# A gate row loaded over SyncE's queue, evictions ahead of norm work, six token buffers and split weights in the last outputs

## The chip, the cores and the metric

The kernel runs on all eight NeuronCores of one Trainium2 chip, one program on each, with no exchange between cores. Each core serves one request of latent tokens and two of context tokens. The metric is the device time of the slowest core in microseconds, as the median of the runs. A core has five engines that run their own instruction streams and meet in semaphores: TensorE (PE), VectorE (DVE), ScalarE (ACT), GpSimd (POOL) and SyncE (SP). SP issues transfers and computes nothing. POOL also issues transfers, among them all those that change the type on the way.

## The reference

Two layers work on 2560 tokens per core (2048 latent, 512 context) of width 1024. What matters here is how each layer ends:

```
m_s = concatenate([o_a * silu(g_a), merge_heads(o_b) * silu(g_b)]) @ w_out_even   # layer 0
x   = x + gate * m                 # gate: one row of 1024 per kind of token
h   = rmsnorm(x) * (1 + scale) + shift                                            # input of layer 1
xb, g = split(h @ w_in_odd, 2)     # conv, bidirectional RG-LRU, silu gate
m_s = ((outs[0] + outs[1]) * silu(g)) @ w_out_odd                                 # layer 1
x   = x + gate * m
y   = rmsnorm(x) * final_gain
```

Layer 0 has an HGRN2 recurrence and a neighbourhood attention as its mixer; its context keys and values are outputs too (`o_k`, `o_v`).

## The kernel before

The program has the stages `pre`, `hgrn`, `attn`, `out` for layer 0, `rg`, `out` for layer 1. Every engine has its own hand-ordered program, and there is no barrier between `attn`, the first `out`, `rg` and the second `out`. The order of work is what the code of each engine writes down, and semaphores do the rest. `q.wait_ge(*sg["x"].at(key))` waits until event `key` of semaphore `x` has happened.

**End of the attention.** `attn` runs 52 steps. DVE, from step 45 on, multiplies one block of 128 rows of `w_out_e` per step by the latent gate row (`gated`, L1521 to L1524), which needs the gate row in `L.gates[0]` and the block in `L.raw[k]`. Both come in over POOL's queue. POOL issues, in this order: a 1 MB block of `w_in_e`, the four transfers of `load_bare` (the same weights as bf16, not gated, for the context tokens), `load_wout` for blocks 0 to 3, `load_gate`, `load_wout` for blocks 4 to 7, and later `w_in_o`. The gate row is 1024 numbers in a scratch tensor `gscr`, copied to all 128 partitions (512 KB). ACT copies the context keys and values from PSUM to two staging tiles (`("N", w, i)`, L1154), and SP stores them as `o_k` and `o_v`; the third copy waits until the first store has landed, the fourth for the second, and so on. The same ACT queue holds the exponentials of the attention.

**Output stages.** `out` walks over 20 tiles of 128 tokens in the order 16 to 19 (context), then 0 to 15 (latent). In the text a tile's number j is its place in this order. PE makes each tile with 16 matmuls (L904); its banks hold two tiles in layer 0 and four in layer 1, so tile j needs the sum of tile j-2 or j-4. DVE adds the product to the token tile (`add`, L1307; context tiles are multiplied by the gate row first, four operations in place of two), ACT squares and sums a row (`rms`, L987, L989), DVE scales (`scale`). In layer 0 the scaled tile is transposed by PE (L628), and for each group of four tiles ACT and DVE bring the transposes out of PSUM (`turned`: L997 on ACT, L1312 on DVE). PE's next group of transposes needs both of these evictions. In layer 1 `scale` makes the final rows.

Tokens come in pairs of tiles, 1 MB each, into three buffers. SP's queue runs through the pairs: store pair n when its rows are ready, wait until that store has landed, load pair n+3 into the same buffer, go on to pair n+1.

**Before the last stage.** In `rg` DVE and ACT carry eight channel blocks c. `v(c, d)` is the last reader of the convolved input `xc`, `y(c)` makes the block's output (`rg_y`), and the last block's output is made in two parts, `rg_y (7, 0)` for the context tokens and `(7, 1)` for the others. The context weights of the last stage lie where `xc[0]` and the head of `u[0][0]` were.

## Time and profile before

| what | value |
|---|---|
| median of three runs | 1344.78 us (1342.72 to 1349.61) |
| the profiled execution, its own time | 1351.3 us |
| its span, first to last instruction of the slowest core (core 4) | 1349.8 us |
| spans of the eight cores | 1320.5 to 1349.8 us |
| PE, DVE, ACT busy over the span | 922.9, 896.4, 862.4 us |
| granted PE clock, mean of core 4 | 0.878 |

All times in the text are of core 4 unless said otherwise, in microseconds from the start of its span. In a timeline row the columns are the start, the duration, engine and line, operation, output<-input, how many were merged, and in brackets how long the engine had been idle and what ended that. In a row of the waits they are who waited for whom, the total, how often, and the longest. In a row of the transfers they are output<-input, the issuing queue, count, size of one and the time from issue to landing (a median where there are several). In a row of stretches they are the stretch, its length, the busy time of PE, PE weight loads, DVE, ACT and POOL with instructions, the granted PE clock, the busy share of the transfer engines and GB/s. In the chain they are start, duration and what ran. A granted clock of 1.00 is TensorE's level of 2.4 GHz, 0.50 that of 1.2 GHz.

### The profile page before, as it was taken

The numbers are of one execution on the slowest core, as the hardware profiler recorded it, in microseconds if no ns is written. First come the engines' busy times: TensorE is split into PE (matmuls) and PEld (weight loads), VectorE is DVE, ScalarE is ACT, GpSimd is POOL, SyncE is SP. The second block draws the span as 40 slices with busy tenths as digits, with TensorE's granted clock in tenths as the row PEclk, the third lists the DMA queues.
The fourth block names the chain that finished last, engine by engine and source line by source line (L and its number), as shares of the span: only waits on it lengthen the run. The fifth ranks groups of instructions, "written<-read, shape, count | busy, mean of one in ns | idle before, by whom it ended". The sixth has DMA issues, their size and how long they took to land.

```text
span 1349.8 us, 20310 instructions; the slowest of 8 cores (1320.5 to 1349.8 us)
## 1 busy us (share of the span) xinstructions
PE 922.9 (68%) x6481; PEld 445.9 (33%) x6481; DVE 896.4 (66%) x1401; ACT 862.4 (64%) x1254; POOL 133.9 (10%) x139
## 2 busy tenths in 40 slices
PE   1359967676775678887898378976755557641892
PEld 1234433333342334443444233432222222210341
DVE  2446768888788514454454266655998889888955
ACT  4577779698886714554656343447878887795322
POOL 0100101001010151030000210001022220110000
PEclk9999989798897889998999788998877788776896
DMA  8950122104012195677120988661222211008676
GB/s 286 238 114 5 18 23 25 20 1 44 2 18 23 14 148 52 79 103 84 44 33 1 180 172 224 206 193 16 20 20 20 20 10 10 5 1 201 221 211 225
DMA packets 114136, 112.36 MB, mean 83 GB/s; under 512 B 69040, under 2 KB 91760, under 8 KB 113520
## 3 DMA queue, kind: packets, MB, share of 16 engines
q0 software_dynamic: 81728, 34.61, 22.8%
q1 hardware_dynamic: 32304, 76.44, 18.3%
q8 instruction: 55, 0.90, 0.3%
q14 instruction: 49, 0.40, 0.1%
HBM read 116.77 MB, written 24.15 MB: 104 GB/s over the span
## 4 chain that ended last, share of the span: by engine, by line
PE 30%; DVE 23%; DMA 16%; issue 16%; ACT 12%; POOLq 1%; POOL 1%; DVEq 1%; SPq 1%; ACTq 0%
DVE phase L1315 10%; PE psum L800 8%; PE psum L616 6%; DVE phase L1307 6%; PE psum L904 5%; DMA y_all<-phase 4%; DVE phase L1318 3%; DMA phase<-w_mod 3%; PE psum L668 3%; DMA phase<-w_out_o 2%; DMA phase<-gscr 2%; DMA phase<-xall 2%; ACT phase L1098 2%; DVE persist L1307 1%; ACT persist L997 1%
## 5 line engine op out<-in xcount | busy, mean ns | idle before, releaser
L616 PE MATMUL psum<-persist 128*128 128x512 bf16 x1280 | 325.9, 408 | 125.8 <-ACT phase L1258 93.9
L1307 DVE TENSOR_TENSOR phase<-psum,phase 128x512 f32<-128x512 f32 (+4 forms) x220 | 148.5, 695 | 152.3 <-ACT phase L1181 54.3
L616 PEld LDWEIGHTS psum<-persist 128*128 128x128 bf16 x1280 | 128.7, 104 | 300.9 <-issue 183.2
L800 PE MATMUL psum<-persist 128*128 128x512 bf16 x640 | 152.1, 386 | 28.9 <-POOLq L1935 11.4
L904 PE MATMUL psum<-phase,persist 128*128 128x512 bf16 x640 | 146.1, 387 | 13.6 <-DMA phase<-w_out_o 9.9
L987 ACT ACTIVATE phase<-phase 128x1024 bf16<-128x1024 f32 x60 | 63.3, 1055 | 128.3 <-DVE phase L1307 119.5
L1315 DVE SCALAR_TENSOR_TENSOR phase<-phase,psum 128x128 f32<-128x128 f32 x304 | 105.2, 346 | 38.1 <-PE psum L704 7.2
L1315 DVE SCALAR_TENSOR_TENSOR phase<-psum,persist,phase 128x256 bf16<-128x256 f32 (+4 forms) x131 | 107.2, 863 | 12.7 <-ACT phase L1064 4.0
L1163 ACT ACTIVATE phase<-phase 128x768 bf16<-128x768 f32 (+1 forms) x64 | 50.3, 791 | 92.7 <-DVE phase L1307 90.4
L1315 DVE SCALAR_TENSOR_TENSOR phase<-phase 128x512 bf16<-128x512 f32 (+3 forms) x84 | 96.8, 1183 | 16.8 <-ACT phase L1250 12.2
L1307 DVE TENSOR_TENSOR phase<-phase 128x2560 f32<-128x2560 f32 (+6 forms) x61 | 81.4, 1346 | 28.7 <-ACT phase L1273 26.6
L1098 ACT ACTIVATE phase<-phase 128x128 bf16<-128x128 f32 x304 | 94.0, 393 | 0.2
L800 PEld LDWEIGHTS psum<-persist 128*128 128x128 bf16 x640 | 59.5, 99 | 102.9 <-issue 42.8
L904 PEld LDWEIGHTS psum<-phase,persist 128*128 128x128 bf16 x640 | 62.8, 100 | 88.7 <-issue 20.9
L1246 ACT ACTIVATE phase<-psum,persist 128x1024 f32<-128x1024 f32 x64 | 68.7, 1116 | 21.9 <-PE psum L944 21.9
L1809 POOL DMA_DIRECT2D persist<-w_in_e x35 | 31.3, 907 | 514.8 <-PE psum L616 286.8
L1318 DVE TENSOR_TENSOR_SCAN phase<-phase 128x528 f32<-128x528 f32 (+2 forms) x80 | 68.4, 901 | 14.8 <-ACT phase L1051 14.8
L1318 DVE TENSOR_TENSOR_SCAN phase<-phase,persist 128x2048 f32<-128x2048 f32 x16 | 71.7, 4484 | 1.7
L944 PE MATMUL psum<-phase 128*128 128x512 bf16 x160 | 49.5, 424 | 11.1 <-DVE phase L1315 4.6
L1911 POOL CAST phase<-phase 128x512 bf16<-128x512 f32 (+1 forms) x15 | 32.9, 2196 | 228.9 <-DVE phase L1315 228.9
L628 PE MATMUL psum<-persist,phase 128*128 128x128 bf16 x320 | 31.6, 266 | 31.2 <-ACT persist L997 16.7
L1166 ACT ACTIVATE phase<-psum 128x1024 bf16<-128x1024 f32 x40 | 38.7, 1021 | 14.5 <-PE psum L815 14.1
(146 smaller groups left out, 1398.3 us busy)
## 6 DMA issues: line engine op xcount, KB each, us to landing
phase<-xall SPq DMA_DIRECT2D x20, 1024.0 KB, 13.3
xres<-phase SPq DMA_DIRECT2D x10, 1024.0 KB, 8.9
phase<-xres SPq DMA_DIRECT2D x10, 1024.0 KB, 6.6
y_all<-phase SPq DMA_DIRECT2D x10, 1024.0 KB, 8.6
phase<-w_mod SPq DMA_DIRECT2D x8, 1024.0 KB, 16.9
persist<-w_in_e POOLq DMA_DIRECT2D x32, 256.0 KB, 10.3
persist<-w_mod POOLq DMA_DIRECT2D x11, 512.0 KB, 8.5
phase<-pm SPq DMA_DIRECT2D x4, 1280.0 KB, 8.7
```

What stands on the lines that cost most here:

```text
L616: ins = pe.matmul(out, lhsT=w[:, k, c0:c0 + n], rhs=rhs_of(k), start=k == 0, stop=k == 7)
L668: ins = pe.matmul(bk, lhsT=hT_all[:, k, i * 128:(i + 1) * 128], rhs=w[:, k, :], start=k == 0, stop=k == 7)
L800: ins = pe.matmul(bk, lhsT=w[:, k, c0:c0 + 128], rhs=hT_all[:, k, t0:t0 + 512], start=k == 0, stop=k == 7)
L904: ins = pe.matmul(out_bank(l, i, half), lhsT=yT_all[:, k, 128 * i:128 * (i + 1)], rhs=L.woutg[c][:, k, 512 * half:512 * (half + 1)], start ...
L944: pe.matmul(bk[:, 512 * h:512 * (h + 1)], lhsT=L.gw[c % 2][:, 2 * d + gt, :], rhs=L.xcb[:, RG_BLOCKS[b]], start=True, stop=True).then_inc( ...
L987: act.activation(out=junk, in_=xt, func=AF.Square, accum_out=ssq).then_inc(*sg["ssq"].up((p, i)))
L1098: act.activation(out=dst, in_=src, func=AF.Identity, scale=L.dec[si][d][:, n:n + 1]).then_inc(*sg["hg_M"].up((si, h, d, j)))
L1163: act.activation(out=L.P[hh][n % 2][:, 0:w], in_=L.sb[hh][:, 0:w], func=AF.Exp).then_inc(*sg["at_p"].up((n, hh)))
L1246: act.activation(out=(a, u)[gt][:, 1024 * h:1024 * (h + 1)], in_=rg_pair(rg_turn("G", c, 5 * d + i)), func=AF.Tanh, scale=0.5, bias=gbh[:, ...
L1307: return dve.tensor_tensor(out=out, in0=in0, in1=in1, op=op)
L1315: return dve.scalar_tensor_tensor(out=out, in0=in0, scalar=s, in1=in1, op0=op0, op1=op1)
L1318: return dve.tensor_tensor_scan(out=out, data0=d0, data1=d1, initial=initial, op0=ALU.mult, op1=ALU.add)
```

## The change

There are four edits. The gate row of layer 0's latent tokens is issued by SP, ahead of the stores of `o_k`, and no longer by POOL between blocks 3 and 4 of the output weights. In layer 0's output stage `turned` stands before `rms` on ACT and before `scale` on DVE. The last stage has six token buffers for three; pairs 3, 4 and 5 are loaded as soon as `rg_y (7, 1)` is there, and only pairs 6 to 9 wait for a store. The first two of the four transfers of ungated bf16 weights of the last stage are issued after `rg_v (6, 1)`, the other two after `rg_y (6)` as before.

```diff
@@ lay
-            L.xin = [... for name in ("xc1", "a1", "u01")]
+            L.xin = [... for name in ("xc1", "a1", "u01", "u10", "u11", "a0")]
@@
+    OUT_DEPTH = [3, 6]
+    XIN = ["xin0", "xin1", "xin2", "xraw0", "xraw1", "xraw2"]
+    XST = ["xst0", "xst1", "xst2", "wraw0", "wraw1", "wraw2"]
...
-        return OUT_PAIRS[l].index(jp) % 3
+        return OUT_PAIRS[l].index(jp) % OUT_DEPTH[l]
@@ act out
             for j, i in enumerate(OUT_TILES[l]):
+                if l == 0 and j >= 5 and j % 4 == 1:
+                    turned(p, 1, OUT_TILES[0][j - 5] // 4)
                 q.wait_ge(*sg["out_res"].at((p, i, 1)))
                 rms(p, i, out_x(L, l, i), L.junk, L.stats[:, 2 * i:2 * i + 1])
-                if l == 0 and j >= 5 and j % 4 == 1:
-                    turned(p, 1, OUT_TILES[0][j - 5] // 4)
@@ dve out
                 add(i)
+                if l == 0 and j >= 5 and j % 4 == 1:
+                    turned(p, 1, tiles[j - 5] // 4)
                 if j >= 1:
                     scale(tiles[j - 1])
-                if l == 0 and j >= 5 and j % 4 == 1:
-                    turned(p, 1, tiles[j - 5] // 4)
@@ pool attn
-            q.wait_ge(*sg["at_pv"].at((at_step(3, "P", 0), 1)))
-            q.wait_ge(*sg["at_x"].at(("V", 3, 3)))
-            for slot in range(2):
-                q.wait_ge(*sg[f"gate_out{slot}"].at(AT_GATES[2 + slot]))
-            load_gate(pool, 0, 0, "gate_t0")
@@ pool rg
+            q.wait_ge(*sg["rg_v"].at((6, 1)))
+            load_bare(pool, 1, 0, 4)
             q.wait_ge(*sg["rg_y"].at(6))
-            load_bare(pool, 1)
+            load_bare(pool, 1, 4, 8)
@@ sp attn, after table(3)
+            q.wait_ge(*sg["at_pv"].at((at_step(3, "P", 0), 1)))
+            q.wait_ge(*sg["at_x"].at(("V", 3, 3)))
+            for slot in range(2):
+                q.wait_ge(*sg[f"gate_out{slot}"].at(AT_GATES[2 + slot]))
+            load_gate(sp, 0, 0, "gate_t0")
@@ sp out
-                if n >= 3:
-                    q.wait_ge(*sg[f"xst{n % 3}"].at((l, pairs[n - 3])))
+                if n >= depth:
+                    q.wait_ge(*sg[XST[n % depth]].at((l, pairs[n - depth])))
...
                 load(2)
+                q.wait_ge(*sg["rg_y"].at((7, 1)))
+                for n in (3, 4, 5):
+                    load(n)
...
-                if n + 3 < 10:
-                    load(n + 3)
+                if n + depth < 10:
+                    load(n + depth)
```

On POOL, at the end of its program, before the change (`CAST` is the bf16 copy of `xc` for block 7, `w_out_o` the ungated weights):

```order
L1898 DMA phase<-gw 128x4x128
L1911 CAST phase<-phase 128x512 [waits rg_xc,rg_gtmm]
L1911 CAST phase<-phase 128x2048 [waits rg_xc]
L606 DMA phase<-w_out_o 128x2x1024 [waits rg_y]
L606 DMA phase<-w_out_o 128x2x1024 x3
```

and with it:

```order
L1897 DMA phase<-gw 128x4x128
L1910 CAST phase<-phase 128x512 [waits rg_xc,rg_gtmm]
L1910 CAST phase<-phase 128x2048 [waits rg_xc]
L610 DMA phase<-w_out_o 128x2x1024 [waits rg_v]
L610 DMA phase<-w_out_o 128x2x1024
L610 DMA phase<-w_out_o 128x2x1024 [waits rg_y]
L610 DMA phase<-w_out_o 128x2x1024
```

Two of the four transfers no longer stand behind the wait for `rg_y`; they come right behind the cast.

On SP, from the loads ahead of the last stage to the third store, before (`xres` are the tokens, `y_all` the results, `xst` a landed store):

```order
L2039 DMA phase<-xres 128x2x1024 [waits rg_v,rg_xcb]
L2051 DMA phase<-rows 128x1024 [waits rg_y]
L2039 DMA phase<-xres 128x2x1024 [waits rg_mul] x2
L2057 DMA o_rg<-phase 32x128 [waits rg_last]
L2063 DMA y_all<-phase 128x2x1024 [waits y_rows]
L2039 DMA phase<-xres 128x2x1024 [waits xst0]
L2063 DMA y_all<-phase 128x2x1024 [waits y_rows]
L2039 DMA phase<-xres 128x2x1024 [waits xst1]
```

and with the change, to the end:

```order
L2045 DMA phase<-xres 128x2x1024 [waits rg_mul] x2
L2045 DMA phase<-xres 128x2x1024 [waits rg_y]
L2045 DMA phase<-xres 128x2x1024 x2
L2066 DMA o_rg<-phase 32x128 [waits rg_last]
L2072 DMA y_all<-phase 128x2x1024 [waits y_rows]
L2045 DMA phase<-xres 128x2x1024 [waits xst0]
...
L2045 DMA phase<-xres 128x2x1024 [waits wraw0]
L2072 DMA y_all<-phase 128x2x1024 [waits y_rows] x6
```

Three loads moved ahead of the first store, four are left between stores, and the last six stores have no load and no wait for a landing between them.

On ACT in layer 0's output stage, tiles j = 4 to 6, before:

```order
L987 ACTIVATE phase<-phase 128x1024 [waits out_res]
L989 ACTIVATE phase<-phase 128x1 [waits ssq]
L987 ACTIVATE phase<-phase 128x1024 [waits out_res]
L989 ACTIVATE phase<-phase 128x1 [waits ssq]
L997 ACTIVATE persist<-psum,persist 128x512 [waits xnT,Amod]
L997 ACTIVATE persist<-psum,persist 128x512 x3
L987 ACTIVATE phase<-phase 128x1024 [waits out_res]
```

and with the change:

```order
L991 ACTIVATE phase<-phase 128x1024 [waits out_res]
L993 ACTIVATE phase<-phase 128x1 [waits ssq]
L1001 ACTIVATE persist<-psum,persist 128x512 [waits xnT,Amod]
L1001 ACTIVATE persist<-psum,persist 128x512 x3
L991 ACTIVATE phase<-phase 128x1024 [waits out_res]
L993 ACTIVATE phase<-phase 128x1 [waits ssq]
```

The four evictions of a group now stand ahead of the square of the tile beside them; DVE's do the same against its scaling.

## Rows read from the trace of the kernel before

**Rows 1.** Stretches: the last stage of core 4.

```profile
1220.00:1350.00 130.00, 71.31 (x321) 31.67 (x321) 89.25 (x111) 40.47 (x71) 2.81 (x4) 0.79 0.74 223
```

**Rows 2.** The chain that ended last, 1215 to 1350.

```profile
1276.45 6.12 DMA y_all<-phase
...
1283.09 9.47 DMA y_all<-phase
...
1341.18 0.69 DVE phase L1307
```

**Rows 3.** Waits, 1243 to 1350.

```profile
DVE phase L1307 <- DMA phase<-xres: 25.4, 6, 5.1
```

**Rows 4.** DVE's timeline at attention's step 45: the first gated block.

```profile
778.90 1.23 DVE L1307 TENSOR_TENSOR phase<-persist,phase 128x1024 bf16<-128x1024 f32 x1 [24.00 <-DMA phase<-gscr]
```

**Rows 5.** ACT's timeline, 771 to 788: third and fourth copy, exponentials between.

```profile
771.82 0.60 ACT L1154 ACTIVATE phase<-psum 128x512 f32<-128x512 f32 x1 [11.71 <-DMA o_k<-phase]
784.46 1.71 ACT L1163 ACTIVATE phase<-phase 128x768 bf16<-128x768 f32 x2 [12.04 <-DVE phase L1307]
786.67 0.60 ACT L1154 ACTIVATE phase<-psum 128x512 f32<-128x512 f32 x1 [0.51 <-DMA o_k<-phase]
```

**Rows 6.** Transfers of the whole span: token loads, gate row on POOL's queue.

```profile
phase<-xres SPq DMA_DIRECT2D x10, 1024.0 KB, 6.6
...
phase<-gscr POOLq DMA_DIRECT2D x1, 512.0 KB, 30.1
```

**Rows 7.** Transfers issued in 799 to 800: the context gate row, on SP's queue.

```profile
phase<-gscr SPq DMA_DIRECT2D x1, 512.0 KB, 5.4
```

**Rows 8.** Transfers issued in 746 to 747: last bare weights, output block 0.

```profile
persist<-w_out_e POOLq DMA_DIRECT2D x1, 512.0 KB, 23.1
```

**Rows 9.** Transfer issued at 756.4: the second o_k (the first went at 753.3).

```profile
o_k<-phase SPq DMA_DIRECT2D x1, 256.0 KB, 30.1
```

**Rows 10.** PE's timeline: transposes of V, the event that the gate row waits for.

```profile
742.78 0.62 PE L774 MATMUL psum<-persist,phase 128*128 128x128 bf16 x8
```

**Rows 11.** Waits, 802 to 905: layer 0's output stage.

```profile
DVE phase L1307 <- DMA phase<-xall: 13.8, 6, 3.5
...
PE psum L628 <- ACT persist L997: 5.5, 4, 1.4
```

**Rows 12.** DVE's timeline: tile 18, and second half of tile 19, layer 0.

```profile
890.73 1.29 DVE L1307 TENSOR_TENSOR phase<-psum,phase 128x512 f32<-128x512 f32 x2 [2.49 <-DMA phase<-xall]
...
894.06 0.69 DVE L1307 TENSOR_TENSOR phase<-psum,phase 128x512 f32<-128x512 f32 x1 [0.51 <-PE psum L904]
```

**Rows 13.** POOL's timeline from 1186: cast of block 7, ungated weights.

```profile
1186.30 4.35 POOL L1911 CAST phase<-phase 128x2048 bf16<-128x2048 f32 x1 [6.48 <-DVE phase L1315]
1220.97 2.81 POOL L606 DMA_DIRECT2D phase<-w_out_o  x4 [30.32 <-DVE persist L1307]
```

**Rows 14.** Ungated weights by issue: first of four; first and second together.

```profile
phase<-w_out_o POOLq DMA_DIRECT2D x1, 512.0 KB, 13.2
...
phase<-w_out_o POOLq DMA_DIRECT2D x2, 512.0 KB, 16.7
```

**Rows 15.** PE's timeline from 1218.

```profile
1243.60 0.37 PE L885 MATMUL psum<-persist 128*32 128x128 f32 x1 [24.84 <-DVE persist L1737]
1253.90 63.87 PE L904 MATMUL psum<-phase,persist 128*128 128x512 bf16 x288 [9.93 <-DMA phase<-w_out_o]
```

**Rows 16.** DVE's timeline from 1244: rg_y (7, 0), gated weights, tiles 2, 3, 4.

```profile
1244.31 0.69 DVE L1307 TENSOR_TENSOR persist<-phase 128x512 bf16<-128x512 f32 x1 [0.17 <-DVE phase L1307]
...
1249.52 9.17 DVE L1307 TENSOR_TENSOR phase<-persist 128x1024 bf16<-128x1024 f32 x8
...
1265.90 1.28 DVE L1307 TENSOR_TENSOR phase<-psum,persist 128x512 f32<-128x512 f32 x2
...
1273.64 1.28 DVE L1307 TENSOR_TENSOR phase<-psum,phase 128x512 f32<-128x512 f32 x2
```

**Rows 17.** Core 7, a stretch of the last stage.

```profile
1275.00:1290.00 15.00, 15.00 (x72) 6.81 (x70) 7.66 (x12) 4.05 (x9) 0.00 (x0) 1.00 0.77 229
```

More of the change, by code:

```diff
@@ L263, in lay @@
             L.fg = at("xc0", 1024, 4096)
-            L.xin = [at(name, 2048).rearrange("p (j n) -> p j n", j=2) for name in ("xc1", "a1", "u01")]
+            L.xin = [at(name, 2048).rearrange("p (j n) -> p j n", j=2) for name in ("xc1", "a1", "u01", "u10", "u11", "a0")]
             L.junk = at("xc1", 512, 2048).bitcast(BF16)
@@ L600, in load_wout, with load_bare @@
         e.dma_start(out=lays[plan.index(("out", l))].raw[k], in_=src[k * 128:(k + 1) * 128, :]).then_inc(*out_loaded(l, k).up((l, k), 16))
-    def load_bare(e, l):
-        for k in range(0, 8, 2):
+    def load_bare(e, l, k0=0, k1=8):
+        for k in range(k0, k1, 2):
             src = (w_out_e, w_out_o)[l][k * 128:(k + 2) * 128, :].rearrange("(k p) n -> p k n", p=128)
@@ L1623, in add @@
             def add(i):
-                q.wait_ge(*sg[f"xin{out_slot(l, i // 2)}"].at((p, i // 2)))
+                q.wait_ge(*sg[XIN[out_slot(l, i // 2)]].at((p, i // 2)))
                 xt = out_x(L, l, i)
@@ L2027, in out @@
             dst = xres if l == 0 else y_all
-            pairs = OUT_PAIRS[l]
+            pairs, depth = OUT_PAIRS[l], OUT_DEPTH[l]
             def load(n):
                 jp = pairs[n]
-                if n >= 3:
-                    q.wait_ge(*sg[f"xst{n % 3}"].at((l, pairs[n - 3])))
+                if n >= depth:
+                    q.wait_ge(*sg[XST[n % depth]].at((l, pairs[n - depth])))
                     if l == 0:
-                        q.wait_ge(*sg["xn"].at((p, 2 * pairs[n - 3] + 1)))
+                        q.wait_ge(*sg["xn"].at((p, 2 * pairs[n - depth] + 1)))
                 if l == 1:
                     q.wait_ge(*sg[f"xst{out_slot(0, jp)}"].at((0, jp)))
-                sp.dma_start(out=L.xin[n % 3], in_=src[256 * jp:256 * (jp + 1), :].rearrange("(j p) n -> p j n", p=128)).then_inc(*sg[f"xin{n % 3}"].up((p, jp), 16))
+                sp.dma_start(out=L.xin[n % depth], in_=src[256 * jp:256 * (jp + 1), :].rearrange("(j p) n -> p j n", p=128)).then_inc(*sg[XIN[n % depth]].up((p, jp), 16))
             if l == 1:
@@ L2062, in out @@
                     q.wait_ge(*sg["out_res"].at((p, 2 * jp + 1, 1)))
-                sp.dma_start(out=dst[256 * jp:256 * (jp + 1), :].rearrange("(j p) n -> p j n", p=128), in_=L.xin[n % 3]).then_inc(*sg[f"xst{n % 3}"].up((l, jp), 16))
-                if n + 3 < 10:
-                    load(n + 3)
-            for n in range(7, 10):
-                q.wait_ge(*sg[f"xst{n % 3}"].at((l, pairs[n])))
+                sp.dma_start(out=dst[256 * jp:256 * (jp + 1), :].rearrange("(j p) n -> p j n", p=128), in_=L.xin[n % depth]).then_inc(*sg[XST[n % depth]].up((l, jp), 16))
+                if n + depth < 10:
+                    load(n + depth)
+            for n in range(10 - depth, 10):
+                q.wait_ge(*sg[XST[n % depth]].at((l, pairs[n])))
         def rg(p, L):
```

## The prediction

> **What bounds the kernel now.** I read the chain that ended last first, then in its places the waits, the timelines of the engines and the landing times of single transfers. Three places of this change lie on it. The profiled execution took 1351.3 (span 1349.8, 1.5 around it), which is 6.5 above the median of 1344.78; I work out differences against its span and take them off the median unchanged.
>
> The largest is the last stage. Its chain is a row of stores, the first 6.1 and the following ones about 9.5 long [rows 2], in a stretch where no engine is full: of 130 us PE is busy for 71.3 and DVE for 89.3, with 223 GB/s moved [rows 1]. DVE waited six times for a token pair, 25.4 in all [rows 3]. The loop is: store n lands, pair n+3 is loaded, DVE adds, store n+2. Before it PE sat idle until 1253.90 for the ungated weights, which POOL issued only at 1220.97 [rows 13, 15].
>
> In the attention DVE was idle for 24.0 at step 45 until the gate row was there [rows 4]; the row took 30.1 from issue to landing [rows 6]. In layer 0's output stage PE waited four times, 5.5 in all, for ACT's evictions, and DVE six times, 13.8 in all, for tokens [rows 11].
>
> **The gate row.** Its transposes of V end at 743.4 [rows 10], so SP, which has nothing else by then, issues it at about 743.6, ten microseconds ahead of the first o_k (753.3). On SP's queue the same kind of row landed in 5.4 [rows 7]; with some contention I take 7 to 10, so it is there before DVE asks for it at 754.9 (778.90 less 24.0) [rows 4]. What is late next? Block 0 of the gated weights, issued right behind the ungated ones, landed 23.1 after 746.5, at 769.6 [rows 8]. Then comes ACT: its third copy of keys waited until 771.82 for the first o_k, and its fourth until 786.67 for the second [rows 5], since the first took up to 18.5 (from 753.3) and the second 30.1 [rows 9]. The exponentials that began at 784.46 stand between these copies and could start near 775, but those behind the fourth copy cannot pass 786.67 unless the second o_k lands earlier. The same bytes cross the same transfer engines, so I expect it to land where it did: the 24.0 of idle time turn into waits for weights and for o_k. What is left is the 0.5 that ACT waited after that copy for DVE's add; I take **0.5**. Bounds: upwards, ACT's fourth copy could come right behind the exponentials, at about 777, which gives 10; downwards, `w_in_o`, which waits for a product of PE that now comes earlier, would join the queue before the second o_k is out. Its price I bound by two such transfers of 0.5 MB at the last stage's 223 GB/s [rows 1], 4.5; I take 3 as the lower end.
>
> The Trainium skill, DMA: Bandwidth & Descriptors, section Issuing engines are not separate DMA queues, speaks against this edit: transfers started on different engines run on the same 16 transfer engines, and another issuer saves only issue time. By that alone the row would land no earlier; by the section Queues, rings and completion order on the same page, each transfer engine takes turns between its queues, and a row alone on its queue need not wait behind 9 MB. The traces' 30.1 and 5.4 are of different load and don't decide it; the sum takes the second for the row and the first for everything behind it.
>
> **Evictions first.** ACT's square and root of a tile stand between the transposes and ACT's four evictions; PE's wait is 5.5 / 4 = 1.4 per group [rows 11]. They fit: with the swap PE waits for nothing there. DVE's scaling comes four evictions later, and PE's transposes need it only after the next 16 matmuls. So PE alone would gain 5.5. But SP's loop over three buffers, unchanged here, delivers the last pair for an add at 890.73, and PE's last product was added at 894.06 [rows 12]. With PE 5.5 ahead, tile 19's product follows the sums of tiles 16 and 17, which wait for the pair before. `rg`'s first products need banks freed by the sums of tiles 18 and 19, which come at 892 to 893 and not at 894.75. I take **2.4**; bounds 0 (the token loop hides it all) and 5.5.
>
> **The last stage.** Four steps.
>
> (1) Ungated weights. The cast of block 7 ends at 1190.65, `rg_v (6, 1)` is past, so the first two transfers go 30 us earlier [rows 13] into idle queues. The other two are issued at 1221 and 1221.7 as the first two were. Those landed in 13.2 and, from the median of 16.7 over both, in 20.2 [rows 14], so the weights are complete at 1241.9. PE can start behind the transpose at 1243.60 and `rg_y (7, 0)` at 1245.0, for 1253.90 [rows 15, 16].
>
> (2) DVE is then the next bound. It multiplies the gated weights until 1258.69 and needs (1273.64 - 1265.90) / 2 = 3.87 for a context tile [rows 16]. So the sums of tiles 0 to 3 are complete at 1261.1, 1263.5, 1267.4 and 1271.2, and with four tiles of banks PE can begin tile 7 at 1271.3.
>
> (3) From there PE sets the pace. Its 288 matmuls took 63.87, of which about 1.5 is the slow clock at its start, so a tile of 16 is (63.87 - 1.5) / 18 = 3.47 [rows 15]. Thirteen tiles are 45.1: PE ends at 1316.4. DVE has slack, since a latent tile has two operations where the 3.87 were four.
>
> (4) The tail after the last product: from the last half add at 1341.18 over the square, the root, the final multiply and the last store to the end of the span at 1349.8, 8.6 [rows 2]. The end is 1325.0, the gain **24.8**.
>
> Do the tokens keep up? Pairs 3 to 5 come before they are asked for (DVE needs pair 3 near 1275; their 3.1 MB, issued at 1249.6, are through by 1264 at 223 GB/s [rows 1]). Store 0 goes out at 1269, store 1 at 1275.5, and with landings of 6.1, 6.1, 9.5 and 9.5 [rows 2] the last load is issued at 1301.8 and lands 6.6 later [rows 6]. Tile 18's first half comes at 1311: 2 to 3 to spare. Cover that could go: if the weights come no earlier, PE starts at 1253.90, runs 69.3 + 1.5 without a break to 1324.7, and the end is 1333.3, a gain of 16.5.
>
> **Sum.** 0.5 + 2.4 + 24.8 = 27.7; 1344.8 - 27.7 = 1317.1, and 1323.6 for an execution like the profiled one. I predict **1317**.
>
> **The rivals.**
>
> *The weights stay late* (0.15). For it: transfers on two queues share, and the second pair may take as long as the old fourth. Then 16.5 + 2.9 = 19.4 and **1325.4**.
>
> *The token loop sets the end* (0.08). SP still waits for a landing after each of its first four stores, with six loads queued. It decides from 2.5 us more over the three cycles on; at 13 a cycle in place of 9.5 the last pair comes 8 too late: **1325**, and up to 1331 with 15.
>
> *The attention's stall goes altogether* (0.10). The second o_k may land early, since the gate row left the other queue. On top of the sum 6 to 9: **1309**.
>
> *A lowered clock* (0.02). Every core's PE is denser. On core 7, 72 matmuls filled 15 us at a granted 1.00, the 2.4 GHz level [rows 17]. At the 1.2 GHz level the 13 tiles would cost 45 more; nothing in the stretch points there. I price a fifth of that, 9: **1326**. The Trainium skill, TensorE: Matmul & The Clock Gate, Part 1, has a limiter that takes a die to 13/16 of its clock when three of its cores run dense matmuls; by it the 13 tiles would take 10.4 longer, an estimate. This trace disagrees so far, with 1.00.
>
> *The row blocks SP's queue* (0.02), the slower side. If the gate row moves at the rate of the first o_k, 256 KB in 18.5 [rows 5], its 512 KB land near 780 and both o_k queue behind it. ACT's copies then stand at about 798 and 813, and the 27 lost there cancel the rest: **1344** and more. It decides from a landing of the row past 754; each us beyond costs about one. Against it: 5.4 in rows 7, and few, long rows of 4 KB where o_k has short ones.
>
> *It does nothing* (0.03): another wait, in `rg` say, is longer than seen: **1342**.
>
> **How the numbers follow.** The forecast has 0.60, with an own range of 1312 to 1322. With the weights late, the token loop and half of the early o_k 0.88 is inside 1307 to 1331, which is my range. Half a per cent is 6.7 us, about what a measurement here can tell from no change. Only the last two rivals are not faster by that: faster 0.95, same 0.03, slower 0.02.
>
> **What would show it.** DVE's 24.0 before the first gated block becomes about 15, ended by `w_out_e`; ACT's fourth copy stays within 2 of where it was. PE's wait for L997 is gone, with DVE's waits for `xall` as long as before or longer. PE starts the last stage about 9 earlier, waits for DVE between tiles 4 and 7, then runs to its end without a break; the waits for `xres` vanish; the last stage's stores no longer form the chain, and from PE's last product to the end is 8.6. Wrong would be a first o_k later than 772, a wait for `xres` late in the stage, or PE at 1253.

## The result, and the profile after

The changed kernel took **1325.52 us** (median of 4 executions, 1324.76 to 1330.87) against 1345.19 of the kernel before beside it: a ratio of 0.986, 95% interval 0.9824 to 0.9896. The gain is 19.7; 27.7 were predicted, 1317 for 1325.5. The profiled execution took 1325.11, with a span of 1323.5 on core 6. In some executions the cores of one die are granted a lower clock over much of their length and the time is longer by up to 60 us (1375.23 in one, with means of 0.79 to 0.81 on four cores), and these are left out of the ratios. Line numbers moved by four: the last products are L908 (L904 before), the last transpose L889 (L885), ACT's copies of keys L1158 (L1154), DVE's additions and multiplications L1311 (L1307).

**The last stage.** PE's timeline of core 6, against [rows 15]:

```profile
1236.36 0.37 PE L889 MATMUL psum<-persist 128*32 128x128 f32 x1 [24.86 <-DVE persist L1741]
1236.95 77.61 PE L908 MATMUL psum<-phase,persist 128*128 128x512 bf16 x313 [0.22 <-issue]
```

The 9.93 of waiting for the ungated weights are gone, and PE runs from 0.6 behind the transpose to its end without a pause. What DVE of the same core waits for, 1236 to the end (columns: who <- whom, us in total, times, longest), against [rows 3]:

```profile
DVE phase L1311 <- PE psum L908: 7.5, 8, 1.4
DVE phase L1654 <- ACT phase L993: 0.7, 2, 0.5
```

No wait for `xres` is left: DVE now waits for PE. The chain that ended last has PE where [rows 2] have stores:

```profile
1275.20 11.87 PE psum L908 x49
1287.16 12.30 PE psum L908 x49
1299.51 10.74 PE psum L908 x49
1310.30 4.28 PE psum L908 x19
1314.67 0.70 DVE phase L1311
...
1317.27 1.28 DVE phase L1319
```

From the last half sum at 1314.67 to the end of the span at 1323.5 are 8.8. But PE's own row is too long: 77.61, where the prediction has 72.8 from the transpose to the last product. PE's timeline of core 2 in the same execution:

```profile
1223.88 0.37 PE L889 MATMUL psum<-persist 128*32 128x128 f32 x1 [24.82 <-DVE persist L1741]
1224.05 15.48 PE L908 MATMUL psum<-phase,persist 128*128 128x512 bf16 x64
1241.01 55.70 PE L908 MATMUL psum<-phase,persist 128*128 128x512 bf16 x256 [1.49 <-DVE phase L1311]
```

Here 1241.01 + 55.70 - 1223.88 = 72.8, 3.48 for each of the last sixteen tiles. The granted clock tells the two cores apart. Stretches of 10 us, first core 6 of die 1, then core 2 of die 0 (columns: us, PE busy with its matmuls, granted clock as a share of 2.4 GHz, DMA share, GB/s):

```profile
1240.00:1250.00 10.00, 10.00 (x43) 0.90 1.03 411
1250.00:1260.00 10.00, 9.91 (x38) 0.81 0.26 102
1260.00:1270.00 10.00, 9.95 (x44) 0.93 0.51 176
1270.00:1280.00 10.00, 9.91 (x40) 0.84 0.70 218
1280.00:1290.00 10.00, 9.91 (x42) 0.88 0.80 254
```

```profile
1250.00:1260.00 10.00, 9.88 (x47) 1.00 0.76 289
1260.00:1270.00 10.00, 10.00 (x49) 1.00 0.71 233
1270.00:1280.00 10.00, 10.00 (x48) 1.00 0.49 180
```

PE is busy all the time on both, but core 6 gets 38 to 44 matmuls into ten microseconds and core 2 gets 47 to 49. All four cores of die 0 have 72.8 to their last product; cores 4 to 7 have 79.3, 78.1, 78.2 and 79.3.

**The attention.** DVE's first gated block, ACT's copies on core 6, and three landings, against [rows 4] to [rows 9]:

```profile
773.52 1.23 DVE L1311 TENSOR_TENSOR phase<-persist,phase 128x1024 bf16<-128x1024 f32 x1 [20.12 <-DMA persist<-w_out_e]
```

```profile
772.71 0.60 ACT L1158 ACTIVATE phase<-psum 128x512 f32<-128x512 f32 x1 [14.05 <-DMA o_k<-phase]
779.08 1.71 ACT L1167 ACTIVATE phase<-phase 128x768 bf16<-128x768 f32 x2 [5.77 <-DVE phase L1311]
782.55 0.60 ACT L1158 ACTIVATE phase<-psum 128x512 f32<-128x512 f32 x1 [1.76 <-DMA o_k<-phase]
```

```profile
phase<-gscr SPq DMA_DIRECT2D x1, 512.0 KB, 7.8
...
persist<-w_out_e POOLq DMA_DIRECT2D x1, 512.0 KB, 27.2
...
o_k<-phase SPq DMA_DIRECT2D x2, 256.0 KB, 23.9
```

The gate row lands in 7.8 instead of 30.1, and DVE then waits for `w_out_e` block 0. In the mean of the eight cores DVE's idle time went from 20.9 to 16.5, and its first gated block from 23.2 to 18.8 behind ACT's first copy; ACT's fourth copy, which waits for the second `o_k`, went only from 30.8 to 30.2. The 4.4 that DVE gained end there.

**Layer 0's output stage**, waits of core 6 from 802 to 905, against [rows 11]:

```profile
DVE phase L1311 <- DMA phase<-xall: 15.6, 5, 4.8
...
PE psum L632 <- DVE phase L1315: 7.6, 5, 2.5
```

PE's wait for ACT's evictions (5.5 before) has no row any more. In the mean of the eight cores DVE's wait for tokens went from 10.8 to 16.9, and PE's wait for the rows that DVE scales, which was there before, from 3.0 to 6.3. So 3.3 of the 5.6 that PE gained come back. Most of what is added stands in the last nine tiles, right behind waits of DVE for tokens of 2.9 to 5.4 each.

**Stretches of all cores.** Single cores differ by several microseconds, so from here on I use means over the eight cores, each read from its own timelines. N is ACT's first copy of keys (L1158), O the first product of layer 0's output stage, R the first tap of the recurrent layer, F the last transpose (L889), P the end of the last product.

```
                       N to O   O to R   R to F   F to P   P to end
before                  46.9     99.5    339.6     81.3     22.9
changed                 45.7     96.9    339.4     75.8      9.5
```

### The profile page after: what moved, and what is told of

It reads as the page before. It is cut to its first block, busy times and chain, and to the rows that moved or that the text cites. A ratio compares the mean times of both kernels' runs of the same rounds, so it can differ in the third digit from the quotient of the medians.

```text
span 1323.5 us, 20199 instructions; the slowest of 8 cores (1306.2 to 1323.5 us)
## 1 busy us (share of the span) xinstructions
PE 922.7 (70%) x6374; PEld 449.5 (34%) x6481; DVE 896.2 (68%) x1401; ACT 861.2 (65%) x1254; POOL 133.0 (10%) x138
## 4 chain that ended last, share of the span: by engine, by line
PE 27%; DVE 25%; issue 18%; DMA 14%; ACT 13%; POOLq 1%; DVEq 1%; POOL 1%; ACTq 0%; SPq 0%
DVE phase L1319 10%; PE psum L804 8%; DVE phase L1311 8%; PE psum L620 7%; DMA xres<-phase 4%; DVE phase L1322 3%; PE psum L908 3%; DMA phase<-w_mod 3%; PE psum L672 3%; DMA phase<-xall 3%; DMA persist<-w_out_e 2%; ACT phase L1102 2%; ACT phase L1277 1%; DVE persist L1311 1%; DMA persist<-w_mod 1%
## 5 line engine op out<-in xcount | busy, mean ns | idle before, releaser
L1311 DVE TENSOR_TENSOR phase<-psum,phase 128x512 f32<-128x512 f32 (+4 forms) x220 | 148.7, 694 | 128.4 <-ACT phase L1185 55.3
L908 PE MATMUL psum<-phase,persist 128*128 128x512 bf16 x624 | 149.8, 398 | 3.0 <-DVE phase L1311 1.7
L1319 DVE SCALAR_TENSOR_TENSOR phase<-phase 128x512 bf16<-128x512 f32 (+3 forms) x84 | 96.7, 1181 | 16.9 <-ACT phase L1254 12.5
L1311 DVE TENSOR_TENSOR phase<-phase 128x2560 f32<-128x2560 f32 (+6 forms) x61 | 81.4, 1345 | 28.1 <-ACT phase L1277 26.0
L804 PEld LDWEIGHTS psum<-persist 128*128 128x128 bf16 x640 | 60.4, 100 | 104.2 <-issue 45.7
L908 PEld LDWEIGHTS psum<-phase,persist 128*128 128x128 bf16 x640 | 64.3, 102 | 80.6 <-issue 28.2
```

The lines of the kernel that those rows point to most:

```text
L804: ins = pe.matmul(bk, lhsT=w[:, k, c0:c0 + 128], rhs=hT_all[:, k, t0:t0 + 512], start=k == 0, stop=k == 7)
L908: ins = pe.matmul(out_bank(l, i, half), lhsT=yT_all[:, k, 128 * i:128 * (i + 1)], rhs=L.woutg[c][:, k, 512 * half:512 * (half + 1)], start ...
L1311: return dve.tensor_tensor(out=out, in0=in0, in1=in1, op=op)
L1319: return dve.scalar_tensor_tensor(out=out, in0=in0, scalar=s, in1=in1, op0=op0, op1=op1)
```

## The experiments

Each ratio compares the executions of a kernel with those of the kernel before on the same chip, with its 95% interval. The first four single-part kernels ran on one chip and the rest on another; that of the first comparison is not recorded. The time is that of the slowest of eight cores, and cores differ by 11 to 38 within one execution, so "cores" gives a second measure: how much earlier the mean core ends than before, over the dies whose mean granted clock is at least 0.877, with its standard error. The choice of that limit counts as well: with 0.87 the 20.2 of the last stage alone becomes 18.9 and the last four rows become 1.4 to 1.5 larger, so differences of 1 or 2 in this column are not shown. "F to end" is a mean over the cores of the profile; "late" lists by how much each pair of cores (0 and 1, 2 and 3, ...) exceeds the 72.8 from F to P, as a mean of the pair, in the kernels whose PE starts at F.

```
                                 ratio (interval)         cores       N to R  F to end  late by pair
before                           -                        -           146.4   104.2
changed (the result)             0.986  (0.9824, 0.9896)  -           142.6    85.3     0, 0, 5.9, 6.0
gate row alone                   0.9998 (0.9977, 1.0019)   0.9 +-1.1  143.8   104.4
evictions alone                  1.0001 (0.9984, 1.0018)   1.5 +-0.9  144.2   104.5
last stage alone                 0.9869 (0.9831, 0.9907)  20.2 +-1.4  145.3    82.0     0, 0, 0, 0
six buffers, weights late        0.9895 (0.9867, 0.9924)  15.9 +-0.9  146.8    88.2
changed, again                   0.9811 (0.9764, 0.9858)  22.5 +-1.2  141.6    82.8     1.8, 0, 1.0, 1.0
split weights, three buffers     1.0004 (0.9975, 1.0033)  -0.7 +-1.2  145.6   103.0
four staging buffers             0.9765 (0.9721, 0.9808)  28.1 +-1.2  137.0    82.9     1.7, 0, 0.8, 1.8
staging, gated weights later     0.9753 (0.9705, 0.9802)  31.6 +-1.1  135.9    81.9     1.7, 0, 1.1, 2.1
gate row and last stage          0.9804 (0.9765, 0.9843)  21.1 +-1.1  143.0    82.9     0, 0, 2.6, 2.5
evictions and last stage         0.9828 (0.978,  0.9876)  18.3 +-1.4  143.0    82.8     1.8, 0, 0, 0.9
last stage alone, again          0.984  (0.9794, 0.9886)  18.1 +-1.5  145.1    82.2     0, 0, 0, 1.7
zero weights in the last stage   0.9794 (0.9755, 0.9832)  23.6 +-1.0  141.1    82.0     0, 0, 0, 0
```

### One part alone

Gate row, from the kernel before:

```diff
 pool:
-            load_gate(pool, 0, 0, "gate_t0")        # with its waits
 sp, ahead of the o_k stores:
+            load_gate(sp, 0, 0, "gate_t0")          # with the same waits
```

> The kernel before with the gate row issued from SyncE alone; evictions, token buffers and late weights stay as they were. By the prediction's account the time falls by 0.5 to 1 (from 1345.2 to about 1344.5), DVE's 24.0 idle in the attention turns into 14 to 20 ended by w_out_e block 0, and the first product of layer 0's output stage comes 1 earlier counted from ScalarE's first copy of keys. By the rival (the attention's stall goes altogether, and something later in the kernel gave it back) the stretch from ScalarE's first copy to that product shortens by 6 or more, and the time is 1339 or less.

The time did not move by anything that can be measured (0.9998); N to O is 45.9 against 46.9. DVE's wait is the 19.99 expected, ended by `w_out_e`:

```profile
775.29 1.23 DVE L1307 TENSOR_TENSOR phase<-persist,phase 128x1024 bf16<-128x1024 f32 x1 [19.99 <-DMA persist<-w_out_e]
```

Evictions, from the kernel before:

```diff
             for j, i in enumerate(OUT_TILES[l]):
+                if l == 0 and j >= 5 and j % 4 == 1:
+                    turned(p, 1, OUT_TILES[0][j - 5] // 4)
                 q.wait_ge(*sg["out_res"].at((p, i, 1)))
                 rms(p, i, out_x(L, l, i), L.junk, L.stats[:, 2 * i:2 * i + 1])
-                if l == 0 and j >= 5 and j % 4 == 1:
-                    turned(p, 1, OUT_TILES[0][j - 5] // 4)
```

> The kernel before with ScalarE's and VectorE's evictions of the transposes put ahead of the norm work of a tile, and nothing else. By the prediction's account the stretch from the first product of layer 0's output stage to the first tap of the recurrent layer shortens by 2.4 to 3.0 and the time by as much (about 1342.5). By the rival that the token loop of three buffers hides it, both stay within 0.5; by the rival that it and the gate row only work together, 0 to 1.

O to R went from 99.5 to 96.9, the size expected, and the cores' mean from before by 1.5 +-0.9; the slowest core shows nothing of it (1.0001). Over all profiles with two staging buffers O to R is 98.3 in the mean of the seven with the old order, and 96.2 in the mean of the five with the new order: 2.1.

This run shows something else besides. Its cores 0 and 1 were granted 0.81 through their whole last stage; core 0's stretches, its last products, and its wait for tokens from 1225 on:

```profile
1240.00:1250.00 10.00, 9.91 (x38) 0.81 0.10 43
1250.00:1260.00 10.00, 9.91 (x38) 0.81 0.74 273
1290.00:1300.00 10.00, 9.91 (x39) 0.81 0.72 217
```

```profile
1225.13 86.03 PE L904 MATMUL psum<-phase,persist 128*128 128x512 bf16 x313 [2.61 <-DMA phase<-w_out_o]
```

```profile
DVE phase L1307 <- DMA phase<-xres: 21.0, 6, 4.8
```

The last products of these two cores end 89.0 and 93.1 behind the transpose, 6 to 12 later than on the other six. Yet the two cores end 104.8 and 102.6 behind it, and the other six 103.8 to 105.5. With three buffers the row of stores sets the end, and this clock costs nothing there. The same execution has cores 2 and 3 at 0.81 for some 260 of the microseconds between 95 and 401, and cores 0 and 1 are at 0.81 for 85 without a break, so it is no evidence on what the last stage does to the clock.

### The last stage, whole and by halves

Last stage alone, from the kernel before:

```diff
+    OUT_DEPTH = [3, 6]
-            L.xin = [... for name in ("xc1", "a1", "u01")]
+            L.xin = [... for name in ("xc1", "a1", "u01", "u10", "u11", "a0")]
+            q.wait_ge(*sg["rg_v"].at((6, 1)))
+            load_bare(pool, 1, 0, 4)
             q.wait_ge(*sg["rg_y"].at(6))
-            load_bare(pool, 1)
+            load_bare(pool, 1, 4, 8)
...
```

SP's loads and stores of the last stage are as in the whole change; they are left out of this diff.

> The kernel before with six token buffers in the last stage and the ungated weights issued in two halves; gate row and evictions as before. If the last stage is worth the same by itself, it takes 82 to 84 from the last transpose to the end on the cores of the undisturbed die and 87 to 89 on the other, and the time falls by 16 to 17 (about 1328.5). Theory of the clock: when all PEs run the last 80 us dense, one die or both are granted 0.81 to 0.96 in stretches of 10 us, and the cores of that die are 5 to 6 later from the transpose to their last product than those at 1.00 (72.8). Rival: the gate row and the evictions bring the cores of a die closer together in time, and the lower clock comes from that; then all eight are at 1.00 here and the time falls by 21 to 22 (1323.5).

All eight cores ran at 72.8 and F to end is 82.0: 22.2 less than before, the rival's size. That the gate row and the evictions bring the lower clock is thereby only possible, not shown; the last two groups test it. PE of core 5:

```profile
1239.16 16.22 PE L908 MATMUL psum<-phase,persist 128*128 128x512 bf16 x64
1256.13 55.70 PE L908 MATMUL psum<-phase,persist 128*128 128x512 bf16 x256 [0.76 <-DVE phase L1311]
```

Six buffers with the weights late leaves out the two `load_bare` lines of that diff.

> The kernel before with six token buffers in the last stage alone; all four ungated transfers are issued late, as before. By the prediction's working PE starts 8 to 10 after the last transpose, runs 69.3 + 1.5 without a break, and the end comes 89 to 90 after the transpose: 14 to 16.5 earlier than before, 1328.7 to 1331. By the theory of the clock a die whose PEs run these 71 dense is granted less than 1.00 there too, at 16 matmuls in 4.2 instead of 3.47, and ends up to 6 later. By the rival that the buffers bring little without the weights, the gain is under 8 (1337 and more).

F to end is 88.2, 16.0 less than before, by the cores 15.9 +-0.9; the prediction's working for this case gives 16.5. No core was lowered. PE of core 5 waits 8.86 for the late weights, as in the kernel before, and then does not pause:

```profile
1252.42 70.53 PE L908 MATMUL psum<-phase,persist 128*128 128x512 bf16 x320 [8.86 <-DMA phase<-w_out_o]
```

Split weights with three buffers is the other half, the `load_bare` lines alone:

> The kernel before with the ungated weights issued in two halves and nothing else; three token buffers. By the prediction's account the token loop (store, load, sum) sets the end, so an earlier start of PE gives nothing: PE begins within 1 of the last transpose instead of 8 after it, the end stays 102 to 105 after the transpose, DVE's waits for xres grow by some 8, and the time stays within 2 of 1345.7. Rival, the early start is worth its 8 by itself: 94 to 97 from transpose to end and about 1338.

Worth nothing (1.0004), as the token loop has it. Core 0's PE starts at once and then stands still five times for DVE, 6.0 in all; the chain is still a row of stores:

```profile
1240.35 16.43 PE L904 MATMUL psum<-phase,persist 128*128 128x512 bf16 x64
...
1303.08 7.07 PE L904 MATMUL psum<-phase,persist 128*128 128x512 bf16 x32 [1.76 <-DVE phase L1307]
```

```profile
1305.12 8.85 DMA y_all<-phase
1314.03 0.37 SPq L2041
1314.49 9.11 DMA y_all<-phase
1323.66 6.42 DMA phase<-xres
```

So the early weights are worth 0 without the buffers and 4 to 6 with them (by the cores 15.9 against 20.2, from F to the end 88.2 against 82.0), and the buffers are worth 16 by themselves.

### Who lowers the clock

The changed kernel was executed a second time, unchanged:

> The changed kernel itself, executed again. Theory of the clock as a matter of the single execution: in the last stage a die is now and then granted 0.81 to 0.96, and not because of what this kernel does; then this profile shows from the last transpose to the end 81.6 to 83 on every core that is granted 1.00 (72.8 to the last product), another die or none is lowered, and the time is 1322 to 1327. Rival, the changed kernel's own doing (its gate row and evictions bring the cores together, which the last stage alone did not do): die 1 or both are at 0.81 to 0.96 between 1240 and 1300 again, with 78 to 79 to the last product.

Neither theory as it stood: three pairs were lowered, both of die 1 and one of die 0, and they were 1 to 2 late instead of 6. Core 1, which was at 1.00 the first time:

```profile
1240.00:1250.00 10.00, 10.00 (x39) 0.81 0.34 132
1250.00:1260.00 10.00, 10.00 (x46) 0.95 0.83 289
```

The ratio was 0.9811 where the first comparison had 0.986; on 1344.8 that is a gain of 25 and of 19. Two comparisons of one kernel differ by 6 to 7, and the forecast missed the first by 8.

Then each of the two small parts was taken out of the changed kernel. Without the evictions' new place:

```diff
-                if l == 0 and j >= 5 and j % 4 == 1:
-                    turned(...)
                 rms(...)
+                if l == 0 and j >= 5 and j % 4 == 1:
+                    turned(...)
```

> The changed kernel with the evictions put back behind the norm work (gate row and last stage as changed). Question one, the sizes: the evictions are worth 2 (per-core mean 1314 to 1316 against 1312 to 1313 of the changed kernel), read between the first product of layer 0's output stage and the first tap, 98 instead of 96. Question two, the clock: so far pairs of cores were granted 0.81 to 0.96 early in the last stage in three profiles of the changed last stage that also had gate row and evictions (and one more with staging buffers), and in none of the two without them. If the evictions bring it, all eight cores are at 1.00 here and have 72.8 from the transpose to their last product; if the gate row brings it, or chance, some pairs have 73.5 to 79.

Without the gate row's new queue:

```diff
+            load_gate(pool, 0, 0, "gate_t0")
-            load_gate(sp, 0, 0, "gate_t0")
```

> The changed kernel with the gate row back on POOL's queue (evictions and last stage as changed). The gate row is worth 0 to 1 (per-core mean 1313 to 1314.5). The clock: if the gate row brings the lower clock, all eight cores are at 1.00 here and have 72.8; if the evictions bring it, or chance, some pairs have 73.5 to 79.

And without both, a second time:

> The last stage alone a second time. If the lower clock belongs to gate row and evictions, all cores have 72.8 again; if it is a matter of the single execution, some pairs have 73.5 to 79 with a profile like those of the changed kernel. The time by cores as before: mean 1315, slowest 1322 to 1326.

All three have lowered pairs. The idea that gate row or evictions bring the lower clock falls with the last of them. Over the eight profiles with real weights whose PE starts at F and is not held up by tokens, 16 of 32 pairs were lowered, always both cores of a pair. The granted clock is 0.81 there in one to three separate stretches of 4 to 15, at the same times on both cores of a pair, and 1.00 between them; nowhere before the last stage do these profiles show 0.81. In the five others (PE starts late, or three buffers) 1 of 20 pairs was lowered, the one shown above, in one unbroken stretch of 85. The cost is 1.1 in the mean over the 64 cores of the eight, and 6.5 on the worst. The pairs are not alike: cores 6 and 7 were lowered in seven of the eight, cores 2 and 3 in none. The chip may matter too: the eighth, with no pair lowered, is the last stage alone on the first chip, and all six on the second chip have at least one.

The last run asks whether it is the data. It leaves the products with `w_out_o` out of the result; `zeros` is a single tile of 128x512 that is read for every product:

```diff
-    rhs=L.woutg[c][:, k, 512 * half:512 * (half + 1)]
+    rhs=zeros if l == 1 else L.woutg[c][:, k, 512 * half:512 * (half + 1)]
```

> The changed kernel whose last output stage multiplies the tokens by zeros instead of by w_out_o (the weights are still loaded, gated and waited for, and PE runs the same 320 matmuls at the same times, but from one zeroed tile; the product with w_out_o is left out of the result). By a theory that the granted clock falls with what the matmuls switch, all eight cores are at 1.00 in the last stage and have 72.8 to the last product; by a theory that it falls with how densely PE runs, whatever the data, pairs of cores are at 0.81 to 0.96 as in the changed kernel's profiles (11 pairs of 16 so far), 73.5 to 79 on them. A single profile with none lowered would speak for the first without proving it.

No pair was lowered, with PE as busy as in the changed kernel. Core 7 of die 1:

```profile
1260.00:1270.00 10.00, 9.88 (x47) 1.00 0.33 117
1270.00:1280.00 10.00, 10.00 (x48) 1.00 0.75 231
1280.00:1290.00 10.00, 10.00 (x48) 1.00 0.76 239
```

One of the eight profiles with real weights has no lowered pair either, so a spared profile is no rarity by the bare count; on the chip of this run all six have one, and cores 6 and 7 in every case. The result leans to the first theory and proves nothing, with a single profile, and with one tile read again and again where the kernel reads sixteen. The Trainium skill, TensorE: Matmul & The Clock Gate, Part 1, calls its limiter data-dependent: all-zero operands don't trip it. This profile is in line with that, as far as one goes in which only the moving operand is zero. The same section has the limiter take the whole die once a third core runs dense, and hold it while the load lasts; the traces have 0.81 on pairs of cores with the other pair of the die at 1.00, a return to 1.00 with PE still busy, and eight dense cores at 1.00 in one profile.

### What holds the attention

Four staging buffers for the keys and values that ScalarE copies out, in the changed kernel:

```diff
+            L.stage += [LA.f32(512) for _ in range(2)]
-                    if n >= 2:
-                        q.wait_ge(*sg[f"okv{n % 2}"].at((p, n - 2)))
-                    act.activation(out=L.stage[n % 2], ...)
+                    if n >= 4:
+                        q.wait_ge(*sg[OKV[n % 4]].at((p, n - 4)))
+                    act.activation(out=L.stage[n % 4], ...)
```

> The changed kernel with four staging buffers in place of two for the eight tiles of keys and values that ScalarE copies out, so that its third and fourth copies wait for no o_k landing. The document's reading is that two waits now end together, DVE's for w_out_e block 0 and ScalarE's for o_k, and that either alone keeps the stall: from the first copy to the first product of layer 0's output stage 45.8 becomes 44 to 46, the time stays within 2 of the changed kernel's, and DVE's wait for w_out_e stays at 14 to 20. Rival, o_k alone holds the attention (which is what the prediction's 0.5 for the gate row rested on): that stretch falls to 37 to 40 and the time by 6 to 9.

My expectation missed, and the rival's direction holds: N to O is 42.1, between the 44 to 46 expected and the 37 to 40 of the rival, against 45.7 and 46.1 in the two profiles of the changed kernel. N to R is 137.0 (141.6 in the changed kernel's second profile), the median 1317.66 (1325.19), and the cores are 5.6 +-1.4 earlier. Core 4, ACT's third copy and DVE's first gated block:

```profile
753.06 0.58 ACT L1160 ACTIVATE phase<-psum 128x512 f32<-128x512 f32 x1
```

```profile
760.16 1.23 DVE L1313 TENSOR_TENSOR phase<-persist,phase 128x1024 bf16<-128x1024 f32 x1 [12.20 <-DMA persist<-w_out_e]
```

The third copy no longer waits (7.4 behind the first, not 19.8). My mistake was to take the two waits as ending together. They stand one behind the other: DVE's wait for `w_out_e` block 0 is as long as in the changed kernel (16.1 in the mean of the cores, 16.5 there). ACT's fourth copy comes 7.2 to 7.3 behind DVE's first gated block on every core here, and 7.2 to 8.2 behind it in the kernel before; in the changed kernel, where it waits for the second `o_k`, it comes 9.0 to 12.6 behind, 11.4 in the mean. These 4.2 are what the second `o_k` took back.

The next kernel takes that away too, and stores the last pair of rows as two tiles:

```diff
-                if n == 45:
+                if n == 48:
                     q.wait_ge(*sg["gate_t0"].at(0))
-                if n >= 45:
-                    gated(p + 1, 0, n - 45)
+                if n >= 48:
+                    gated(p + 1, 0, n - 48)
 output stage of layer 0, instead of gated(p, 0, 7) at its head:
                 add(i)
+                if l == 0 and j < 4:
+                    gated(p, 0, 4 + j)
 last stage:
+                    if n == 9:
+                        sp.dma_start(out=<rows of tile 2 * jp>, in_=L.xin[n % depth][:, 0, :])
```

> The changed kernel with four staging buffers as in the one before, VectorE's eight multiplications of the gated weights moved back (from step 45 of the attention to step 48 for the first four, and between the sums of the first four token tiles of the output stage for the rest), and the last pair of rows stored as two tiles. If the attention stalls on both waits together, taking both away shortens the stretch from the first copy to the first product of the output stage from 45.8 to 30 to 40, by 6 to 15; the output stage gives some of it back, since its tokens and weights cross the same transfer engines, and I expect 3 to 8 from the first copy to the first tap. The tail after the last product goes from 8.9 to 7.5 to 8.5. Together 1313 to 1321. Rival, the transfers as a whole bound this stretch (9 MB and the stores at a full share of the transfer engines): the first tap comes less than 1 earlier, and only the tail moves, about 1324.

N to O fell to 37.0, but O to R rose to 99.0 from 94.9: the new wait is PE for DVE for the first tokens. Core 4, DVE's first sum of the output stage and PE behind it:

```profile
800.88 1.29 DVE L1313 TENSOR_TENSOR phase<-psum,phase 128x512 f32<-128x512 f32 x2 [7.01 <-DMA phase<-xall]
```

```profile
802.91 6.33 PE L910 MATMUL psum<-phase,persist 128*128 128x512 bf16 x16 [8.86 <-DVE phase L1313]
```

What remains is 1.1 from N to R beside the four staging buffers (135.9 for 137.0), and P to end, 7.9 instead of 9.1. This is the kernel with the lowest median of the study: **1315.42** beside 1351.02 of the kernel before and 1325.19 of the changed one, ratio 0.9753 (0.9705 to 0.9802). Its lead over the four staging buffers alone (0.9765) is inside the intervals; that over the changed kernel is 9.1 +-1.3 by the cores.

## Why the prediction was right in most steps, and where it missed

**The gate row: right in kind, small in size.** It landed in 7.8 (7 to 10 said), DVE's idle time is ended by `w_out_e` block 0 (16.5 in the mean of the cores, about 15 said), and ACT's fourth copy moved by 0.6 (within 2 said). N to O is 45.7 in the mean of the five profiles with the row on SP and 47.2 in the mean of the seven without it and with two staging buffers: 1.5, where 0.5 stood in the sum. The four staging buffers show the cause that the prediction named, the second `o_k`, as real, and as worth 4 to 6 (4.6 from N to R, 5.6 +-1.4 by the cores).

**Evictions first: right.** 2.1 for 2.4. PE's wait for ACT has gone, and the three-buffer token loop takes the rest, though at another place than the prediction had it: it let the loop act on the sums of the last tiles, which `rg` needs, and left PE's transposes free. The traces have it in PE's waits for scaled rows, 3.0 before and 6.3 after, behind DVE's waits for tokens.

Both together, N to R: 145.8 in the mean of the five profiles with neither, 141.8 of the three with both: 4.0 for 2.9.

**The last stage: its mechanism right, its size off by 5.9.** Most steps hold one by one: weights in time for the transpose, one wait of PE for DVE at tile 4 (1.49; the prediction let it lie between tiles 4 and 7), 72.8 to the last product, no wait for `xres`, no stores in the chain. On the cores at 1.00 the forecast of 81.4 from F to the end meets 81.8 to 83.7. The missing 5.9 of the 24.8 are three pieces, by the eight-core means of the result's profile (104.2 to 85.3, 18.9):

- **2.0, the stage before.** The prediction took it from core 4, the slowest, 106.2 from F to end. The mean core had 104.2. Core 4's stage was the longest of the eight (102.9 to 106.2), and a saving taken from the longest is too large for the mean core.
- **3.0, the pace of PE.** This is the step that failed: "From there PE sets the pace ... 3.47" for every tile. On die 1 the granted clock was 0.81 to 0.96 and the same products took 5.3 to 6.5 longer. The prediction had it as a rival with a chance of 0.02, on the ground that dense stretches of the trace before showed 1.00; it forecast 1326 for it. That price was a fifth of what the 1.2 GHz level would cost on all cores, and the runs never show that level there, so the 1325.5 is no confirmation. Nor is it one for the two other rivals with that number, the late weights (1325.4) and the token loop (1325): PE starts 0.2 to 0.6 behind the transpose on all cores, and no core waits for `xres`. With zero weights, and all pairs at 1.00, the ratio was 0.9794, on 1344.8 the same 1317.1 as the forecast, with an interval of 1311.8 to 1322.2; the second comparison with real weights, 0.9811, lies inside it, so times alone don't show this cost, the profiles do.
- **0.9, the tail:** 9.5 from P to end for 8.6.

The stages add to 3.8 + 18.9 = 22.7 in the result's profile; the changed kernel's second comparison has 22.5 +-1.2 by the cores. The 19.7 of the result lie 3 below that. The repetition (0.9811, where 0.986 was) shows differences of this size between two comparisons of one kernel; that they come from the maximum over eight scattered cores is likely and not shown.

What stays open: why a pair is lowered in one execution and not in the next, and whether a denser PE makes it likelier. 16 of 32 against 1 of 20 speaks for it, but the kernels differ in when PE starts as well as in how it is held up, and the chip is mixed in: on the first chip the one dense profile has 0 of 4, on the second the six dense ones have 14 of 24 and the only other one 0 of 4.

## What to carry to other kernels

When a change takes the slack out of a stage, look for what the slack was hiding: here the stores covered 85 us at a clock of 0.81 at no cost, and once PE set the end, 37 or 38 us at that clock cost 5.3 to 6.5. Take the stage to be saved from the mean of all cores, not from the slowest one, and compare mean cores besides the slowest where a gain is under 1%. Where two waits end near each other, ask which is left once the first is gone: the gate row alone gave about 1, the buffers behind it 4 to 6.

## What the runs showed of the hardware

- The granted clock falls by pairs of cores (0 and 1, 2 and 3, ...), both always together, to 0.81 in separate stretches of 4 to 15 us in the last stage, with 1.00 between them, which gives values such as 0.90 or 0.95 as means over ten microseconds. It returns to 1.00 while PE is still fully busy (core 1: 0.81, 0.95, then 1.00).
- Eight cores with PE busy for 70 us ran at 1.00 throughout in one profile with real weights, and in the one with zeros.
- A 512 KB load of long rows on SP's otherwise empty queue landed in 7.8, where it took 30.1 behind the weights on POOL's queue; 256 KB of `o_k`, issued ten microseconds later on SP's queue, took 23.9 beside those weights.
